# A hybrid decoder layer on eight cores: the first stage in another order, own tiles ahead of the halo tiles

### What is the reference?

```python
u = jnp.einsum('btd,de->bte', x, w_in)          # 1024 -> 7 * 512
q_a, k_a, v_a, q_r, k_r, v_r, g_r = jnp.split(u, offs, axis=-1)
# attention: 8 heads x 64, windows up to 2048 back: K and V of own and earlier rows
# retention, 4 heads x 128, chunks of 128:
k_dec = k * jnp.exp(lg[None, :] * (C - 1.0 - n[:, None]))[None, :, :, None]
new_state = jnp.exp(lg * C)[None, :, None, None] * state + jnp.einsum('bkhd,bkhv->bhdv', k_dec, v)
```

### What does the change do?

The list `first` is turned round: K, Q and V of the own groups come first, with the table and mask items at the end of group 4 and the flips in groups 5 to 7, one after each K or Q unit; then the sample tile; then the halo tiles. The last two state updates and four of the twelve taps stand at the end of the list. Weight chunks are loaded in the order K, Q, V at the start, then those of retention, one with each own group (keys, values, queries, gate). Slots of the x buffers, semaphore counts and the columns of the norm maxima follow the new order. No arithmetic is changed. The core of the diff (renamed loop variables and semaphore counts left out):

```diff
@@ -58,10 +58,10 @@
 
     near = [("halo", i) for i in range(NFAR, NHALO)]
     far = [("halo", i) for i in range(NFAR)]
-    tiles = near[0:4] + far[0:2]
+    halo = near[0:4] + far[0:2]
     for k in range(12):
-        tiles += near[4 + k:5 + k] + far[2 + 2 * k:4 + 2 * k]
-    tiles += [("samp", 0)] + [("own", i) for i in range(16)]
+        halo += near[4 + k:5 + k] + far[2 + 2 * k:4 + 2 * k]
+    tiles = [("samp", 0)] + halo + [("own", i) for i in range(16)]
     first_head, halo_units, group_units = [], [], []
     for p, (kind, idx) in enumerate(tiles):
...
-    samp_units = [("q", NHALO), ("k", NHALO), ("sv", NHALO), ("qr", NHALO), ("kr", NHALO), ("vr", NHALO), ("gate", NHALO)]
+    samp_units = [(what, 0) for what in ("q", "k", "sv", "qr", "kr", "vr", "gate")]
     own_units = [[(what, NHALO + 1 + i) for what in ("qr", "kr", "vr", "gate")] for i in range(16)]
     place, act_after, dve_after, bank, before = {}, {}, {}, {}, {}
     na = nd = 0
     last = {}
-    for u in sum(halo_units, []) + sum(group_units, []) + samp_units + sum(own_units, []):
+    for u in sum(group_units, []) + samp_units + sum(halo_units, []) + sum(own_units, []):
         place[u] = len(place)
         second = u[0] in ("qr", "kr", "vr", "gate") and u[1] > NHALO
...
     NT = len(tiles)
-    P_SAMP, P_OWN = NHALO, NHALO + 1
-    far_at = [p for p in range(NHALO) if tiles[p][1] < NFAR]
-    near_at = [p for p in range(NHALO) if p not in far_at]
-
-    norm_units = [(what, g) for g in range(8) for what in ("kT", "qT") if what == "kT" or g >= 4]
+    P_SAMP, P_OWN = 0, NHALO + 1
+    far_at = [p for p in range(1, P_OWN) if tiles[p][1] < NFAR]
+    near_at = [p for p in range(1, P_OWN) if p not in far_at]
+
+    norm_units = [(what, g) for g in range(4, 8) for what in ("kT", "qT")] + [("kT", g) for g in range(4)]
     norm_no = {u: i for i, u in enumerate(norm_units)}
...
 
     first = []
     flips = list(range(24))
-    for p in range(NHALO):
-        todo = [("unit", u) for u in halo_units[p]]
-        if p >= 2:
+    for g in range(4, 8):
+        us = [("unit", u) for u in group_units[g - 4]]
+        todo = us[0:4] if g == 4 else [("load_x", turn(g) + 1, (0, 1, 2, 3))] + us[0:4] + [("norm", ("qT", g - 1))]
+        todo += [("cols", (4, 5, 3, 6)[g - 4])] + us[4:8] + [("squares", ("kT", g))] + us[8:10]
+        todo += [("norm", ("kT", g)), ("squares", ("qT", g))] + us[10:12]
+        if g == 4:
+            todo += [("table", i) for i in range(4)] + [("mask", 0)]
+        else:
+            todo = sum([[t] + ([("flip", flips.pop(0))] if t[0] == "unit" and t[1][0] != "v" else []) for t in todo], [])
+        if g == 7:
+            todo.append(("far_first", 0))
+        first.extend(todo)
+    first += [("unit", u) for u in samp_units[0:3]] + [("norm", ("qT", 7))] + [("unit", u) for u in samp_units[3:]]
+    for p in range(1, P_OWN):
+        todo = [("unit", u) for u in halo_units[p - 1]]
+        if p >= 3:
             todo[1:1] = [("kv", p - 2), ("state", p - 2)]
         if p in near_at:
             g, q = divmod(near_at.index(p), 4)
@@ -409,29 +432,16 @@
                 todo.append(("squares", ("kT", g)))
             if q == 1:
                 todo.append(("norm", ("kT", g)))
-            if q < 2 and g >= 1:
-                todo.insert(0, ("load_x", [4 * g + 4 + 2 * q, 4 * g + 5 + 2 * q]))
+            if q < 2 and g < 3:
+                todo.insert(0, ("load_x", turn(g) + 1, (2 * q, 2 * q + 1)))
         else:
             todo.insert(0, ("far", far_at.index(p)))
-        if 4 <= p < 8:
-            todo.append(("table", p - 4))
-        if p == 8:
-            todo.append(("mask", 0))
-        if p >= 14 and flips:
-            todo.append(("flip", flips.pop(0)))
+        if p >= 12 and p % 3 == 0 and p < 36:
+            todo.append(("tap", (p - 12) // 3))
         first.extend(todo)
-    for g in range(4, 8):
-        us = [("unit", u) for u in group_units[g - 4]]
-        todo = [("load_x", list(range(4 * g + 4, 4 * g + 8)) if g < 7 else [32])] + us[0:4]
-        if g == 4:
-            todo[2:2] = [("kv", NHALO - 2), ("state", NHALO - 2)]
-            todo[5:5] = [("kv", NHALO - 1), ("state", NHALO - 1)]
-        else:
-            todo.append(("norm", ("qT", g - 1)))
-        todo += us[4:8] + [("squares", ("kT", g)), ("taps", g - 4)] + us[8:10]
-        todo += [("norm", ("kT", g)), ("squares", ("qT", g))] + us[10:12]
-        first.extend(todo)
-    first += [("unit", u) for u in samp_units[0:3]] + [("norm", ("qT", 7))] + [("unit", u) for u in samp_units[3:]]
+    for p in (P_OWN - 2, P_OWN - 1):
+        first += [("kv", p), ("state", p)]
+    first += [("tap", k) for k in range(8, 12)]
...
             elif u[1] == P_SAMP:
-                x_t = xg[0][:, 0, :, :]
-                e.wait_ge(s_xg[0], 64 * 4 + 16)
+                x_t = xfar[3]
+                e.wait_ge(s_xfar[3], 16)
             else:
                 c0 = h0s[u[1]] * 128
...
+                e.wait_ge(s_flip, 24)
...
-        def load_x(k):
-
-            row = NFAR + k
-            if k >= 8:
-                e.wait_ge(s_pj, place[group_done(k // 4 - 2)] + 1)
-            e.dma_start(out=xg[k // 4 % 2][:, k % 4, :, :].rearrange("p c t -> p (c t)"), in_=xt[row]).then_inc(s_xg[k // 4 % 2], 16)
+        def load_x(n, q):
+
+            g = (n + 4) % 8
+            if n >= 2:
+                e.wait_ge(s_pj, place[group_done((n + 2) % 8)] + 1)
+            e.dma_start(out=xg[n % 2][:, q, :, :].rearrange("p c t -> p (c t)"), in_=xt[NFAR + 4 * g + q]).then_inc(s_xg[n % 2], 16)
 
         def load_far(k):
-            if k >= 4:
+            if k == 3:
+                e.wait_ge(s_pj, place["gate", P_SAMP] + 1)
+            elif k >= 4:
                 e.wait_ge(s_pj, place["vr", far_at[k - 4]] + 1)
             e.dma_start(out=xfar[k % 4].rearrange("p c t -> p (c t)"), in_=xt[tiles[far_at[k]][1]]).then_inc(s_xfar[k % 4], 16)
...
             load_cols(1, q)
-            load_x(q)
+            load_x(0, q)
         e.dma_start(out=identb, in_=c_ident).then_inc(s_identb, 16)
         e.dma_start(out=hsel, in_=c_hsel).then_inc(s_identb, 16)
-        for j in (2, 4, 5):
+        for j in (0, 2):
             for q in range(4):
                 load_cols(j, q)
-        for k in range(4):
-            load_x(4 + k)
-            if k < 3:
-                load_far(k)
+        for q in range(4):
+            load_x(1, q)
         e.wait_ge(s_const, 96)
-        for what, x in first:
+        for what, x, *more in first:
             if what == "unit":
                 pool_combine(e, x)
+            elif what == "cols":
+                for q in range(4):
+                    load_cols(x, q)
+            elif what == "far_first":
+                e.dma_start(out=xfar[3].rearrange("p c t -> p (c t)"), in_=xt[NHALO + 16]).then_inc(s_xfar[3], 16)
+                for k in range(3):
+                    load_far(k)
             elif what == "far":
                 if x + 3 < NFAR:
                     load_far(x + 3)
-                if x < 12:
-                    load_cols((0, 3, 6)[x // 4], x % 4)
             elif what == "load_x":
-                for k in x:
-                    load_x(k)
+                for q in more[0]:
+                    load_x(x, q)
             elif what == "squares":
                 squares(x)
-            elif what == "taps":
-                b = x
-                if b == 0:
-                    e.wait_ge(s_pj, place["vr", far_at[-1]] + 1)
+            elif what == "tap":
+                b, i = divmod(x, 3)
+                if x == 0:
                     e.wait_ge(s_fsc, 16)
                     e.wait_ge(s_tmm, 4)
-                for i, dil in enumerate(DILS):
-                    src = bass.AP(cache, (b * 2048 + 2048 - 128 * dil) * 1024, [[dil * 1024, 128], [1, 1024]])
-                    e.dma_start(out=taps[3 * b + i], in_=src).then_inc(s_taps, 16)
+                if x == 8:
+                    e.wait_ge(s_pj, place["vr", far_at[-1]] + 1)
+                src = bass.AP(cache, (b * 2048 + 2048 - 128 * DILS[i]) * 1024, [[DILS[i] * 1024, 128], [1, 1024]])
+                e.dma_start(out=taps[x], in_=src).then_inc(s_taps, 16)
 
 
     s_qkv32 = sem("sample_qkv_in")
```

More of the change, by code:

```diff
@@ L384, in ret_index, with turn, v_turn @@
     def ret_index(p):
-        return p if p < NHALO else p - 1
+        return p - 1
+    def turn(g):
+        return (g + 4) % 8
+    def v_turn(m):
+        return (m + 16) % 32
     rot_after, total = {}, 0
     for p in range(NT):
-        total += 4 if p >= NHALO else 2
+        total += 4 if p == P_SAMP or p >= P_OWN else 2
         rot_after[p] = total
@@ L396, in group_done, with x_slot @@
         return ("vr", near_at[4 * g + 3]) if g < 4 else ("v", 4 * g + 3)
+    def x_slot(g):
+        return turn(g) % 2
     first = []
     flips = list(range(24))
-    for p in range(NHALO):
-        todo = [("unit", u) for u in halo_units[p]]
-        if p >= 2:
+    for g in range(4, 8):
```

(35 more changed lines are left out.)

### What does the profiler show before the change?

One profiled execution on the slowest core, in us unless ns is written; L12 is line 12 of the kernel. 1 busy time (PEld: TensorE's weight loads), 2 busy tenths in 40 slices (PEclk: granted clock), 3 DMA queues, 4 the chain that ended last, 5 costly groups with the idle time before them and its releaser, 6 DMA issues.

```text
span 1368.0 us, 22470 instructions; the slowest of 8 cores (1343.7 to 1368.0 us)
## 1 busy us (share of the span) xinstructions
PE 1091.8 (80%) x6876; PEld 545.1 (40%) x6998; DVE 564.8 (41%) x1394; ACT 373.3 (27%) x567; POOL 588.2 (43%) x704
## 2 busy tenths in 40 slices
PE   3766789889447888887763529999899989998995
PEld 1433445334223444444431215444344434443442
DVE  0222224122563566777865630157206720761022
ACT  1111222222102445555541212212232123112300
POOL 5454556444102232336761116533374347325732
PEclk9888999989767999999996769999999999999998
DMA  9887865866314455556548988712493259215601
GB/s 145 127 126 109 143 101 84 175 149 154 101 43 111 125 130 133 135 129 181 169 139 229 202 175 133 138 32 93 79 158 102 93 95 156 74 47 95 106 31 46
DMA packets 97819, 163.88 MB, mean 120 GB/s; under 512 B 11068, under 2 KB 53308, under 8 KB 96680
## 3 DMA queue, kind: packets, MB, share of 16 engines
q0 software_dynamic: 31952, 74.24, 34.7%
q1 hardware_dynamic: 63440, 79.79, 20.1%
q10 hardware_dynamic: 2312, 8.41, 1.5%
HBM read 196.74 MB, written 39.88 MB: 173 GB/s over the span
## 4 chain that ended last, share of the span: by engine, by line
PE 60%; DMA 13%; DVE 8%; issue 6%; ACT 5%; POOL 4%; POOLq 1%; SPq 1%; DVEq 0%; ACTq 0%
PE pp L1540 17%; PE pp L1567 16%; PE pp L558 11%; DMA arenaZ<-GS 4%; PE pp L535 4%; PE pp L1513 3%; ACT arenaX L1283 3%; PE pp L1204 3%; DMA arenaY<-c_cs 3%; DMA arenaX<-w_in 2%; DMA kTp<-arenaY 2%; DVE arenaX L1333 1%; PE pp L1556 1%; POOL arenaX L827 1%; POOL gT L850 1%
## 5 line engine op out<-in xcount | busy, mean ns | idle before, releaser
L558 PE MATMUL pp<-arenaX,arenaY 128*128 128x512 bf16 (+2 forms) x1014 | 242.4, 387 | 45.1 <-DVE arenaY L730 16.1
L1540 PE MATMUL pp<-arenaY 128*128 128x512 bf16 x999 | 232.8, 388 | 14.9 <-ACT arenaY L1623 13.1
L1567 PE MATMUL pp<-arenaX,arenaY 128*128 128x512 bf16 x1002 | 221.8, 379 | 3.5 <-POOL arenaY L1791 2.2
L1791 POOL TENSOR_TENSOR arenaY<-arenaY 128x512 bf16<-128x512 f32 x128 | 132.5, 1035 | 101.0 <-ACT arenaY L1640 100.8
L558 PEld LDWEIGHTS pp<-arenaX,arenaY 128*128 128x128 bf16 x1080 | 105.9, 102 | 157.8 <-issue 65.0
L1540 PEld LDWEIGHTS pp<-arenaY 128*128 128x128 bf16 x1024 | 99.3, 99 | 132.6 <-issue 24.7
L1567 PEld LDWEIGHTS pp<-arenaX,arenaY 128*128 128x128 bf16 x1024 | 99.6, 98 | 121.1 <-issue 3.1
L1283 ACT ACTIVATE arenaX<-pp,negm 128x1024 bf16<-128x1024 f32 x96 | 106.7, 1111 | 92.8 <-PE pp L1204 85.5
L813 POOL TENSOR_TENSOR arenaY<-arenaY 128x256 bf16<-128x256 f32 (+4 forms) x76 | 47.4, 624 | 192.1 <-DVE arenaY L730 191.9
L535 PE MATMUL pp<-arenaY,arenaX 128*128 128x512 bf16 x384 | 93.9, 404 | 38.0 <-DMA arenaY<-xt 22.7
L1640 ACT ACTIVATE arenaY<-pp 128x512 f32<-128x512 f32 x128 | 76.4, 597 | 164.3 <-PE pp L1540 138.6
(11 more groups left out here) (195 smaller groups left out, 1473.3 us busy)
## 6 DMA issues: line engine op xcount, KB each, us to landing
arenaY<-w_up POOLq DMA_DIRECT2D x64, 512.0 KB, 6.7
arenaY<-xt POOLq DMA_DIRECT2D x49, 256.0 KB, 6.5
arenaX<-VV SPq DMA_DIRECT2D x69, 130.0 KB, 3.4
OB<-arenaX SPq DMA_DIRECT2D x32, 260.0 KB, 2.1
arenaY<-OB SPq DMA_DIRECT2D x32, 260.0 KB, 3.2
arenaX<-w_down POOLq DMA_DIRECT2D x8, 1024.0 KB, 14.5
arenaX<-w_in POOLq DMA_DIRECT2D x28, 256.0 KB, 14.3
arenaX<-xt POOLq DMA_DIRECT2D x26, 256.0 KB, 6.2
```

The source lines that it names most:

```text
L558: ins = e.matmul(out[:, c0:512], lhsT=x_t[:, c, :], rhs=wj[j][:, c, c0:512], start=c == 0, stop=c == 7)
L1540: ins = e.matmul(ps[use % 4], lhsT=wup[rk % 4][:, k % 2, c, :], rhs=x1T[:, c, :], start=c == 0, stop=c == 7)
L1567: ins = e.matmul(ps[use % 4], lhsT=hT[:, c, t * 128:(t + 1) * 128], rhs=wdn[:, c, half * 512:(half + 1) * 512], start=c == 0, stop=c == 31)
L1791: e.tensor_tensor(out=hT[:, k, :], in0=relu_t[hk % 2], in1=relu_t[hk % 2], op=ALU.mult).then_inc(s_hT, 1)
```

### What were the times without the change?

| | us |
|---|---|
| median of 3 runs | 1376.92 (1376.44 to 1497.17) |
| profiled execution, own time | 1369.59 |
| profiled execution, span of the slowest core (core 4) | 1368.0 |
| spans of the eight cores | 1343.7 to 1368.0 |
| TensorE busy | 1091.8 (80%) |
| VectorE, ScalarE, GpSimd busy | 564.8, 373.3, 588.2 |
| DMA queue of GpSimd (q0) | 74.24 MB, 34.7% of 16 engines |
| DMA queue of SyncE (q1) | 79.79 MB, 20.1% |

### Faster or slower?

The edit cost 2.2% of the run time.

The changed kernel takes 1409.43 us, median of 4 runs (1397.74 to 1462.89); the kernel before takes 1376.68 us beside it. The ratio is 1.0219, 95% interval [1.016, 1.0277]: about 2% slower, some 30 us.

What follows compares the result with a forecast made beforehand. TensorE, with holes, was taken to set the first stage's pace; the terms -8 - 17 - 4 - 6 + 11 + 6 + 6 = -12 us gave 1365 us, expected between 1346 and 1381.

Steps and rivals of the forecast that it cites:

- The flips: 24 flips of about 0.6 us move from halo into own groups, partly under 10.7 us of K-store waits: 6 us gained.
- The turn itself: First stage: matmul work the same after as before, only holes and clock can change; no separate term for the turned order.
- Waits for weight columns: Halo tiles need three weight chunks at once, own tiles one after another: 8 of 10.2 us of TensorE's waits go.
- The halo's holes from late cosine tables go: Own K, Q and V need no cosines, so the 13.3 and 4.4 us holes go: 17 us gained.
- GpSimd sets more of the halo's pace: With the halo's other holes gone, GpSimd and the x loads set more of its pace: 6 us given back.
- The end of the stage is uncovered: The state's last two updates close the first stage uncovered, 4 us, and four cache loads at its end add 2 us.
- Table products back to back and the first flip's wait: Four table products stand together and the first flip waits for table store and reload in TensorE's order: 11 us added.
- Denser work gives back 4 us of clock: The stretch from 32 to 60 us, granted 0.76 of the clock, gets denser work: 4 us gained.
- The rival of weight loads lengthening each K store: Weight loads beside own tiles' x loads and stores lengthen K stores, halo stays GpSimd-bound: 1385 us; no separate chance given.

### Why was the prediction wrong?

1365 us was predicted and 1409 us measured. The main cause of the slowdown is the place of the 24 flips: the change put one after each K and Q unit of own groups 5 to 7, so that TensorE, in its own order, waited there for row loads and K stores (33.3 us of waits ahead of flips on the slowest core) at the moment when stores, x loads and weight loads share the DMA engines. (The row loads bring the flips' inputs, through four buffers; "the own stretch" below is the own groups and the sample tile.) With the flips and their row loads alone put back among the halo tiles the ratio to the kernel before fell from 1.0219 to 1.0061, 22 us of some 30; with tables and mask put back as well it was 1.004.

Two steps of the prediction failed, and the first is the larger.

- **The flips: forecast as 6 us gained, because they would run partly under waits that K stores cause anyway. This step failed.** Products go round four PSUM banks, so before the change TensorE met a late K store only four products later, and of VectorE's 32.2 us of waits for K stores 10.7 us reached it. A flip needs ScalarE's copy of the flip before it, and ScalarE stands behind VectorE, which stands behind a K store; so a flip after each K unit spends that slack and makes the wait immediate. TensorE waited 21.8 us there in groups 6 and 7, and 11.5 us for the rows of the first flip. The flips did not fill the waits, they gave them a shorter way to TensorE. With the flips put back VectorE waited about as long for K stores (41.2 us after 43.1), yet the own stretch was 27.7 us shorter and the halo, with the flips in it, 2.0 us longer (medians of the eight cores). Four K buffers in place of two removed the wait behind ScalarE and gained nothing (ratio 1.025): waits for the flips' own row loads rose from 11.5 to 33.8 us in its place, since these loads leave between K stores on the same queue, and one of them took 21.85 us. The Trainium skill, PSUM — Partial Sum Buffer, section "Engine vs sequencer instructions", says that matmuls start and complete in program order. By that rule a flip holds every product behind it, and the trace agrees: TensorE is idle for 10.2 us ahead of one flip.
- **The turn itself: nothing was put in the sum for what it costs the own groups.** With flips and tables back in the halo, the own stretch is still 27.9 us longer than before the change (148.6 after 120.7 us, medians of the eight cores), which eats the halo's gain of 22.1 us and more. What is seen of it: K stores land later (8.9 us median after 4.8), TensorE's waits ahead of K and Q units are 14 to 26 us by core, 3 to 11 us before, and the sample tile waits 6.4 us for an x load issued just ahead of it; the granted clock in the stretch is 0.90 on core 0 after 0.94. How the 27.9 us divide was not tested.

The other steps, each as the prediction had it:

- Waits for weight columns, 8 of 10.2 us away: right. No such wait is left in the changed kernel's first stage.
- The halo's holes from late cosine tables go, 17 us: right for TensorE. Of 16.1 and 4.4 us, 0.7 us remains. VectorE's waits for these tables fell from 34.2 to 14.2 us.
- GpSimd sets more of the halo's pace, 6 us back: right. Waits for its decayed keys rose from 14.6 to 21.5 us. As a whole the halo shrank from 212.0 to 177.1 us, and with the flips and tables back in it by 22.1 us (medians), where the prediction's terms for the halo (8, 17 and 4 us gained, 6 given back) make 23.
- The end of the stage is uncovered, 6 us: right in the main. It grew from 6.5 to 10.1 us, with about 2 us of waits ahead of the last state products. TensorE's wait at the barrier for GpSimd's queue rose from 2.7 to 6.3 us; that the four cache loads issued just before it are the reason was not tried by itself.
- Table products back to back and the first flip's wait, 11 us: too small. The waits alone are 7.1 and 11.5 us, and products behind them ran at the lower clock. With tables spaced out and early the first flip still ran at 74.7 us in place of 79.4, because the read back took 13.28 us.
- Denser work gives back 4 us of clock: right only where it was read. From 32 to 60 us the granted clock rose from 0.76 to 0.89, but from 60 to 90 us, with the first flip's wait in it, it was 0.65 after 0.94. The own stretch as a whole was granted 0.94 before and 0.85 after; the halo went from 0.91 to 0.94.
- The rival of weight loads lengthening each K store was real, but priced at 1385 us. K stores landed in 9.2 us (median) after 4.8 before. With the twelve weight loads beside groups 5 to 7 left out they landed in 6.5 us, and the ratio was 1.0147, about 10 us of the loss, though the intervals just overlap. The Trainium skill, DMA: Bandwidth & Descriptors, section "Queues, rings and completion order", says that each DMA engine takes packets in turn from the queues that have work for it. By that rule GpSimd's loads slow SyncE's stores, and the trace agrees as far as those three medians go; no run here shows the turn by packets.

The parts do not add up simply: flips and weight loads act through the same waits, and taking away one lowers what the other costs. What two buffers, or the table chain, cost alone stays open, because in each trial the row loads of the flips took over. Nor was it tried to keep the flips in the own groups with a second PSUM bank to write to, more row buffers, or a queue of their own.

### What carries over to other kernels?

When small matmuls are slipped between large ones to fill waits, follow what each of them waits for: if it is a copy by an engine that is itself behind a store, it doesn't fill the wait but brings it forward by all the PSUM banks of slack. Work that needs a fresh load and a fresh copy each time belongs where its pieces stand apart and away from stores. Here the 24 flips cost 22 us less among halo tiles, where they follow each other at 4.4 to 4.7 us and no K store is under way, than after K and Q units, 2.2 us apart. The DMA engines need not be idle for that: in the kernel before, the halo's DMA share was 0.77, as high as the changed kernel's own stretch at 0.76, and row loads took up to 16.2 us, yet no flip waited for one. Which counts for more, the distance or the absent stores, was not separated. And an extra buffer helps only if its wait is the last to end; look for what lands next behind it before counting its wait as a gain. Last, read a stretch on all cores before a few us of it are believed: here one step looked like 14 us on one core and was 4 us in the median of eight.

### What did the runs show of the hardware?

A transfer's time depends much on its neighbours: K stores of 256 KB landed in 4.8, 6.5, 7.5, 9.2 and 11.3 us (medians) in the kernel before, in that without the added weight loads, in that with the flips put back, in the changed one and in that with four K buffers. Row loads of 128 KB took 5.6 us in the median and 16.2 us at most in the kernel before, 5.1 and 19.6 us in the changed one, and 7.3 and 22.9 us with four K buffers, where four K stores left within 5 us beside them.

A wait of TensorE costs more than its length. TensorE's timeline of the changed kernel in group 6 (start us, us, instruction, idle before):

```profile
125.21 1.19 PE L613 MATMUL pp<-arenaY,jflipf 128*128 128x256 f32 x2 [10.17 <-ACT arenaY L690]
126.33 1.87 PE L594 MATMUL pp<-gT,hsel 128*8 128x512 bf16 x4
...
135.17 0.59 PE L613 MATMUL pp<-arenaY,jflipf 128*128 128x256 f32 x2
```

The granted clock was 1.00 from 103 to 115 us with TensorE busy throughout, 0.50 (1.2 GHz) from 125.0 to 128.1 us behind the idle time, and 1.00 (2.4 GHz) again from 133.4 to 142 us. The flip behind 10.17 us of idle time took 1.19 us against 0.59 us later, and the four small sums behind it 1.87 us, where others of their kind took 1.03 us.
